# First experts taken by rank, one, two or four side by side, and the first block's attention moved under its projections

## The diff under test

*First block.* The column parameters that the start needs stand first in `cols` and are loaded alone, x comes in two halves, and the rest of `cols` follows later. The routers' weights are one dense array. The projections' order becomes gate, u, k, q; v and the pool input move into the attention loop as fillers, beside the modulation jobs, the pool branch and the conv pointwise. k is normalized with two half reciprocals; q is not normalized: the root of its 16 sums a token enters `bias_scores` as a scalar. The conv's norm stands ahead of the units. The ring has two more slots in this stage, and the modulation slabs have slots by a list. The output projection takes its first four channel tiles before the heads' norm and its last four behind it.

*First experts.* VectorE ranks the 16 experts by their load. Ranks 0 and 1 are units of one expert with 128 places, ranks 2 to 7 three units of two with 64 each, ranks 8 to 15 two units of four with 32 each. The weights are fetched by rank: SyncE waits for the order, reads an expert number from it, and loads gate and up (one slab) or down through eight slots. The units run in the second experts' form, places stationary in one, two or four column tiles, with the gathers two units ahead. The selection of a unit is built from each token's two places. A load above its places sends all experts through the serial loop, in two windows instead of one.

Of the diff the lines that are taken out are mostly left away; the functions above show them.

```diff
+UNITS1 = [(0, 1), (1, 1), (2, 2), (4, 2), (6, 2), (8, 4), (12, 4)]
...
-        ("ident", P), ("ones", P), ("ones64", P), ("before", P), ("iota", P), ("iota8", 8),
+        ("ident", P), ("ones", P), ("ones64", P), ("attn_norm_g", 8), ("c", 8), ("c_ctx", 8),
...
+COLS_EARLY = COLS.at["alibi"][0]
...
+    SLOT_OF |= {("ada", j): k for j, k in enumerate((5, 0, 1, 5, 0, 2, 1, 5, 0, 2, 3, 4))}
+    SLOT_OF |= {("out", 0): 1, ("out", 1): 5}
...
+    PLAN1 = [("gu1", 0), ("gu1", 1), ("down1", 0)]
+    for q in range(2, N_UNITS1 + 1):
+        if q < N_UNITS1:
+            PLAN1 += [("gu1", UNITS1[q][0] + c) for c in range(UNITS1[q][1])]
+        if q > 2:
+            PLAN1 += [("down1", UNITS1[q - 1][0] + c) for c in range(0, UNITS1[q - 1][1], 2)]
+    SLOT1_OF = {name: i % RING_MOE for i, name in enumerate(PLAN1)}
...
+        for t in range(NT):
+            s.dma_start(tokens(x, t), d["x"][0, t * P:(t + 1) * P, :]).then_inc(*x_in[t].mark(n=16))
+        s.dma_start(cols[:, 0:COLS_EARLY], d["cols"][:, 0:COLS_EARLY]).then_inc(*cols_in.mark(n=16))
+        for j in range(3):
+            load(("in", j), None, w1[j])
+        s.dma_start(cols[:, COLS_EARLY:], d["cols"][:, COLS_EARLY:]).then_inc(*cols_late_in.mark(n=16))
+        load(("in", 3), None, w1[3])
+        load(("in", 4), None, w1[4], KD * 256)
+        load(("ada", 0), None, d["w_ada_2"][0])
...
+        s.dma_start(w_routes, d["w_routes"]).then_inc(*params_in.mark("routers", n=16))
...
+        freed = [None, proj1.at("u", 1), proj1.at("k", 3), ada_mm.at(0), ada_mm.at(0), proj1.at("q", 3),
+                 ada_mm.at(1), ada_mm.at(1), ada_mm.at(2), ada_mm.at(2), proj1.at("v", 1), proj1.at("pin", 1)]
+        for j in range(1, 2 * n_ada):
+            load(("ada", j), freed[j], d["w_ada_2"][j])
         for nb in range(2):
+            load(("out", nb), ada_mm.at(3), d["w_out"][nb])
...
+        s.wait_ge(*order_known.at())
+        for i, (what, r) in enumerate(PLAN1):
+            k = SLOT1_OF[what, r]
+            if i < RING_MOE:
+                if before1[i] is not None:
+                    s.wait_ge(*before1[i])
+            else:
+                held, r_ = PLAN1[i - RING_MOE]
+                u_ = [q for q, (r0, n) in enumerate(UNITS1) if r_ + (held == "down1") in range(r0, r0 + n)][0]
+                s.wait_ge(*(up_mm if held == "gu1" else down_mm).at("moe1", u_))
+            for c in range(2 if what == "down1" else 1):
+                ex_ = s.value_load(moe1.order[0:1, r + c:r + c + 1].bitcast(I32), min_val=0, max_val=moe1.n_ex - 1)
+                n = moe1.ft * D if what == "down1" else SLOT
+                w = moe1.wd if what == "down1" else moe1.wg
+                s.dma_start(slots_moe1[k][:, c * n:(c + 1) * n], w[bass.ds(ex_, 1)].rearrange("o p n -> p (o n)")).then_inc(*slot1_in[k].mark(what, r + c, n=16))
...
+        for what in ("gate", "u"):
+            for n in range(2):
+                project(what, n)
+        for n in range(HA):
+            project("k", n)
         modulation(0)
+        e.wait_ge(*qk_sq.at("k", HA - 1))
+        for n in range(2):
+            take_bank(2 + n)
+            e.matmul(banks[2 + n], Call("ones64"), sq[:, n * 512:(n + 1) * 512], start=True, stop=True).then_inc(*k_sums.mark(n))
+            bank_left[2 + n] = [k_var.at(n)]
+        for n in range(HA):
+            project("q", n)
+        conv_mean()
+        e.wait_ge(*qk_sq.at("q", HA - 1))
+        take_bank(4)
+        for t in range(NT):
+            for h in range(HA):
+                m = e.matmul(banks[4][:, t * 8 + 2 * h:t * 8 + 2 * h + 2], sq[:, (HA + h) * T + t * P:(HA + h) * T + (t + 1) * P], Call("ones64")[:, 0:P:64], start=True, stop=True)
+        m.then_inc(*q_sums.mark())
+        bank_left[4] = [q_var.at()]
+        modulation(1)
+        conv_variance()
...
+        def filler(n):
+            if n == 0:
+                project_values(0)
+                conv_pointwise()
+            elif n == 1:
+                project_values(1)
+            elif n == 2:
+                project("pin", 0), project("pin", 1)
+            elif n == 3:
+                modulation(2)
+            elif n == 4:
+                modulation(3)
+            elif n == 5:
+                pool_branch()
+                modulation(4)
+            elif n == 6:
+                modulation(5)
+            elif n == 7:
+                turn_modulation()
+                o_sum(0)
...
+        e.wait_ge(*rest_out.at("pool", 1))
+        e.wait_ge(*rest_out.at("pointwise", 1))
+        for t, nb in ((0, 0), (1, 0), (0, 1), (1, 1)):
+            project_out(t, nb, (2, 3, 0, 1))
+            if (t, nb) == (0, 0):
+                o_sum(1)
         e.wait_ge(*attn_out.at(1))
+        for t in range(NT):
+            for nb in range(2):
+                project_out(t, nb, (4, 5, 6, 7)).then_inc(*out1_mm.mark(t, nb))
+                bank_left[2 * nb + t] = [x1.at(t, nb)]
...
+            def gate_up(q):
+                e.wait_ge(*gathered_v.at("moe1", q))
+                e.wait_ge(*gathered_a.at("moe1", q))
+                for c, r, cs in columns_of(q):
+                    e.wait_ge(*slot1_in[SLOT1_OF["gu1", r]].at("gu1", r))
+                b = q % 2
+                take_bank(b)
+                for k in range(KD):
+                    for c, r, cs in columns_of(q):
+                        w = as_k(slots_moe1[SLOT1_OF["gu1", r]], 2 * nf)
+                        m = e.matmul(banks[b][cs, :], moe.hgp[q % 2][:, k, cs], w[:, k, :], start=(k == 0), stop=(k == KD - 1), tile_position=(0, cs.start))
+                m.then_inc(*up_mm.mark("moe1", q))
+                bank_left[b] = [act_out.at("moe1", q)]
...
+            def down(q):
+                for c, r, cs in columns_of(q):
+                    r2 = r - r % 2
+                    e.wait_ge(*slot1_in[SLOT1_OF["down1", r2]].at("down1", r2 + 1))
+                e.wait_ge(*act_T.at("moe1", q))
+                take_bank(2, 3)
+                for nb in range(2):
                     for f_ in range(ft):
+                        for c, r, cs in columns_of(q):
+                            w = as_k(slots_moe1[SLOT1_OF["down1", r - r % 2]], D, 2 * ft)
+                            m = e.matmul(banks[2 + nb][cs, :], moe.actT[:, f_ * P + cs.start:f_ * P + cs.stop], w[:, r % 2 * ft + f_, nb * 512:(nb + 1) * 512], start=(f_ == 0), stop=(f_ == ft - 1), tile_position=(0, cs.start))
+                m.then_inc(*down_mm.mark("moe1", q))
...
+            for q in range(2):
+                gather(q, 0), gather(q, 1), turn_back(q)
+            for q in range(N_UNITS1):
+                ahead = q + 2 < N_UNITS1
+                gate_up(q)
+                if q > 0:
+                    turn_act(q - 1)
+                if ahead:
+                    gather(q + 2, 0)
+                if q > 1:
+                    scatter(q - 2)
+                if ahead:
+                    gather(q + 2, 1)
+                if q > 0:
+                    down(q - 1)
+                if ahead:
+                    turn_back(q + 2)
+            turn_act(N_UNITS1 - 1)
+            scatter(N_UNITS1 - 2)
+            down(N_UNITS1 - 1)
+            scatter(N_UNITS1 - 1)
...
-                e.tensor_tensor(s2[:, mp, 0:nk], banks[b + mp][:, 0:nk], ali[:, h, T - nk:T], ALU.add).then_inc(*biased.mark(n, mp))
+                o = blk * 8 + 2 * h + mp
+                e.scalar_tensor_tensor(s2[:, mp, 0:nk], banks[b + mp][:, 0:nk], rq[:, o:o + 1], ali[:, h, T - nk:T], ALU.mult, ALU.add).then_inc(*biased.mark(n, mp))
...
+            step(e.scalar_tensor_tensor(key, count, float(n_ex), index, ALU.mult, ALU.subtract))
+            step(e.tensor_tensor(pairs, over_experts(key, 1), over_experts(key, 2), ALU.is_gt))
+            step(e.tensor_reduce(place, pairs, AX, ALU.add))
+            step(e.tensor_tensor(pairs, over_experts(place, 1), over_experts(index, 2), ALU.is_equal))
+            step(e.tensor_tensor(pairs, pairs, over_experts(index, 1), ALU.mult))
+            step(e.tensor_reduce(picks[:, 0, :], pairs, AX, ALU.add))
+            e.tensor_copy(moe.order.bitcast(I32), picks[:, 0, :]).then_inc(*order_known.mark())
```

More of the change, by code:

```diff
@@ L224, in emit @@
     hst = small[:, 424:432]
+    rq = small[:, 432:448]
     ali = Call("alibi").rearrange("p (h k) -> p h k", h=HA)
     inv = Call("inv_count").rearrange("p (j t) -> p j t", j=2)
+    bank1 = {job: n % 2 for n, job in enumerate([(what, n) for what, count in (("gate", 2), ("u", 2), ("k", HA), ("q", HA)) for n in range(count)])}
+    bank1 |= {("v", 0): 5, ("v", 1): 7, ("pin", 0): 5, ("pin", 1): 7}
     units = [(h, blk) for h in range(HA) for blk in range(NT)]
@@ L1418, in vector_program @@
-        e.wait_ge(*v_step.last())
-        e.tensor_tensor(dd, dd, pin[:, :, PADP:end], ALU.subtract).then_inc(*pool_out.mark())
-        e.tensor_scalar(qg, C("q_norm_g"), DH ** -0.5, None, ALU.mult).then_inc(*v_step.step())
-        ms_bank = [2, 3, 4, 1]
-        for n in range(4):
-            e.wait_ge(*qk_sums.at(n))
```

(26 more changed lines are left out.)

815 lines of the change are left out of this document (429 added, 386 removed).

## What the kernel has to compute

```python
h = rms_norm(x, attn_norm_g);  z = h @ w_in
a_val, a_gate, p_in, q, k, v = split(z)
y_conv = conv_mixer(a_val, a_gate, ...)      # gated, 31-tap depthwise conv, layer norm, SiLU, pointwise
y_pool = pool_mixer(p_in, ...)               # windowed means of 2, 4, 8, 16 tokens
q, k = rms_norm per head of 64
o = diff_attention(q, k, v, lam, slopes)     # 4 heads, two score maps each, causal
x = x + concat(y_conv, y_pool, rms_norm(o) * 0.2) @ w_out
hf = rms_norm(x, ffn_norm_g)
x = x + hier_moe(hf, ...)                    # 4 groups of 4 experts, best group, best 2 experts in it
# for each expert e of 16: y += (silu(t @ w_gate[e]) * (t @ w_up[e]) * gates[:, e]) @ w_down[e]
return second_block(x, ...)                  # gated linear attention, mLSTM, 32 experts of width 512
```

## Baseline

| | us |
|---|---|
| median of 3 runs | 1652.6 (1651.35 to 1654.97) |
| the profiled execution | 1650.72 |
| its span, first to last instruction | 1648.9 |
| TensorE busy in it | 1478.8 |
| first block, to the last addition to x | 0 to 223.2 |
| routing, gathers | 223.2 to 281.1 |
| first experts | 281.1 to 469.8 |
| second block | 469.8 to 1648.9 |

### Its profile

How to read it: one execution, slowest core, us unless ns; L and a number is a source line. 1 busy time by engine, 2 the same in 40 slices (tenths; PEclk the granted TensorE clock), 3 DMA queues, 4 the chain that set the end, 5 groups by cost and what they waited for, 6 DMA issues and landing times.

```text
span 1648.9 us, 16545 instructions
## 1 busy us (share of the span) xinstructions
PE 1478.8 (90%) x6910; PEld 899.5 (55%) x6910; DVE 486.1 (29%) x1027; ACT 281.7 (17%) x569; POOL 104.6 (6%) x95
## 2 busy tenths in 40 slices
PE   6946668999959999999999898995899999999995
PEld 4714337778734666477645777864434434344331
DVE  1653323101131372263560111314121222212223
ACT  2023112000031213211221232001111111111111
POOL 0000000000002341242100000000000000000000
PEclk9979678999979999999999999996999999999998
DMA  8449220877751202222112223346799999999970
GB/s 307 181 153 402 108 102 1 301 260 258 266 192 51 103 0 102 66 88 103 51 51 102 103 92 113 106 150 254 316 419 428 425 426 427 426 428 427 426 337 27
DMA packets 31357, 353.63 MB, mean 214 GB/s; under 512 B 7308, under 2 KB 7692, under 8 KB 9008
## 3 DMA queue, kind: packets, MB, share of 16 engines
q1 hardware_dynamic: 31280, 352.53, 54.0%
HBM read 351.47 MB, written 1.05 MB: 214 GB/s over the span
## 4 chain that ended last, share of the span: by engine, by line
PE 86%; DVE 8%; ACT 2%; DMA 2%; issue 1%; SPq 0%; DVEq 0%; ACTq 0%
PE bank L715 17%; PE bank L1293 13%; PE bank L721 8%; PE bank L954 7%; PE bank L1315 7%; PE bank L1197 5%; PE bank L1269 4%; PE bank L968 3%; PE bank L1036 3%; PE bank L1327 2%; PE bank L1043 2%; PE bank L1071 2%; PE bank L1185 2%; DVE zone L1574 1%; PE bank L783 1%
## 5 line engine op out<-in xcount | busy, mean ns | idle before, releaser
L715 PE MATMUL bank<-zone,ring 128*128 128x256 f32 (+1 forms) x992 | 289.5, 454 | 1.6 <-ACT zone L1952 1.0
L715 PEld LDWEIGHTS bank<-zone,ring 128*128 128x128 f32 x992 | 190.9, 193 | 98.3 <-issue 78.3
L721 PE MATMUL bank<-ring,zone 128*128 128x512 f32 x288 | 125.9, 598 | 5.1 <-DVE small L1494 5.1
L1293 PE MATMUL bank<-ring,zone 128*64 128x512 f32 x544 | 119.2, 594 | 0.0
L954 PEld LDWEIGHTS bank<-zone,ring 128*128 128x128 f32 x1024 | 115.5, 192 | 3.4 <-issue 3.4
L954 PE MATMUL bank<-zone,ring 128*128 128x128 f32 x1024 | 115.6, 275 | 0.0
L1293 PE MATMUL bank<-zone 128*64 128x512 f32 x480 | 105.2, 593 | 0.0
L721 PEld LDWEIGHTS bank<-ring,zone 128*128 128x128 f32 x288 | 55.1, 192 | 73.6 <-issue 68.1
L1197 PE MATMUL bank<-zone,ring 128*128 128x256 f32 x384 | 84.2, 379 | 0.0
L1293 PEld LDWEIGHTS bank<-ring,zone 128*64 128x64 f32 x544 | 38.3, 137 | 74.0 <-issue 74.0
L1197 PEld LDWEIGHTS bank<-zone,ring 128*128 128x128 f32 x384 | 72.4, 190 | 9.6
(11 more groups left out here) (321 smaller groups left out, 1506.4 us busy)
## 6 DMA issues: line engine op xcount, KB each, us to landing
ring<-w_up_dram SPq DMA_DIRECT2D x32, 2048.0 KB, 10.0
ring<-w_in_dram SPq DMA_DIRECT2D x24, 2048.0 KB, 8.4
ring<-w_down_dram SPq DMA_DIRECT2D x22, 2048.0 KB, 15.1
ring<-w_gate_dram SPq DMA_DIRECT2D x18, 2048.0 KB, 11.4
zone<-w_down_dram SPq DMA_DIRECT2D x18, 2048.0 KB, 16.3
zone<-w_up_dram SPq DMA_DIRECT2D x16, 2048.0 KB, 15.5
zone<-w_gate_dram SPq DMA_DIRECT2D x14, 2048.0 KB, 12.1
ring<-w_ada_dram SPq DMA_DIRECT2D x12, 2048.0 KB, 8.8
```

Source lines behind the costliest of these rows:

```text
L715: m = e.matmul(banks[b][:, 0:n], w[:, k, j * P:(j + 1) * P], rhs(k), start=(k == 0), stop=(k == KD - 1))
L721: m = e.matmul(banks[b][:, 0:n], lhsT(k), w[:, k, 0:n], start=(k == 0), stop=(k == KD - 1))
L1293: m = e.matmul(banks[n][cs, :], moe.hgp[q % 2][:, k, cs], w[c][:, k, :], start=(k == 0), stop=(k == KD - 1), tile_position=(0, c * SLOTS))
```

## Forecast, written ahead of the run

TensorE, with holes, mostly bounds the part before 469.8 us. Span 1648.9 less 51.7 (first block) less 68.8 (routing, first experts) plus 1 (context load) gave 1529.4; with 1.8 and 1.9 around it 1533 us, range 1520 to 1560.

## Timing with the edit

New time over old: 0.933, so faster.

The changed kernel takes 1542.07 us (median; 1539.19 to 1546.84) against 1653.78 for the kernel before beside it: a ratio of 0.933, with a 95% interval of 0.931 to 0.935. Forecast were 1533 and a range of 1520 to 1560. The profiled execution took 1541.8 us with a span of 1540.0; before it was 1650.72 and 1648.9.

What follows compares the result with a forecast made beforehand.

Steps and rivals of the forecast that it cites:

- context load: After the first experts: it queues behind the second block's first slabs; 1 us added, bounds 0 to 5.
- a margin of 1 us: First experts' end: last gate and up slab lands at 148.5, wanted at 149.3; last down slab 168.1, wanted at 169.
- attention hides beside its jobs: First block's attention: fillers of 3.7 to 6.9 us each cover some 4 us of VectorE and ScalarE per unit.
- So every projection weight is there in time: First block's start: one dense router load replaces a strided one holding the queue 14 us; projection weights done near 40.
- The columns and q's normalization: First block: smaller column load starts TensorE at 17.9 instead of 20.5; q's two halves of the 12.97 us reciprocal vanish.
- the split output projection hides the heads' norm: First block's output: half of 27.5 us of records run before the attention's norm, whose 10.5 us hide behind them.
- six slabs landing until 142: Attention's end: four modulation and two output slabs, 12.6 MB, load from 110.4 until 142; last unit ends at 142.4.
- v 6.9, four modulations of 3.7: First block's attention: TensorE prices of filler jobs lying beside the units, with pin another 6.9 us.
- if second-block stages change length: Second block: instructions unchanged, so no time was given to it; a changed stage length would make the prediction fail.
- loads bind: First experts: the order comes late, so DMA sets the end; 1541 to 1560 us, chance 0.14.
- the rule of the Trainium skill: Weight loads: limit of about 358 GB/s, experts' weights 141 us instead of 118, six slabs 35 instead of 29; near 1541.
- signs for its rivals: TensorE waiting for a weight slab in units shows loads bind; for VectorE in attention, exchange paid beside fillers (1558, chance 0.11).

Runs made afterwards that it cites:

- Experiments 3 and 4: Changed kernel with ranks 8 to 15 as four pairs instead of two fours, 1575.16 us; with all sixteen experts alone, 1698.24 us.
- experiment 2: Changed kernel with expert weights loaded in a fixed order, without waiting for the ranking or reading it; 1538.3 us.
- experiment 1: Changed kernel with v, pin, four modulations and the small branches ahead of the attention, whose eight units follow bare; 1571.25 us.
- experiment 5: Changed kernel with the router weights loaded by four strided transfers instead of one dense one; 1548.53 us.
- experiments 7: Changed kernel with all columns loaded in one piece ahead of the projection weights; 1540.4 us.
- experiment 10: Changed kernel with VectorE again doing q's two reciprocals and two products, results unused; 1543.46 us.
- experiment 6: Changed kernel with ScalarE squaring one number before it waits for x, so its table loads earlier; 1544.2 us.
- experiment 12: The changed kernel run once more, unedited; 1541.4 us, second block 1173.0 us.
- experiment 9: Changed kernel with the same seven units reordered, the two fours in fourth and second last place; 1542.5 us.
- 8 and 11: Changed kernel with windowed means moved to GpSimd, 1536.7 us; and that plus early table load, reordered fours and later weighted sums, 1541.8 us.

## Afterwards

### Why the prediction was right, and where it was off

The span came out at 1540.0, and the sum said 1529.4. By its own terms:

| term | predicted | measured |
|---|---|---|
| TensorE's start | 17.9 | 18.8 |
| first block's last addition | 171.5 (51.7 saved) | 175.4 (47.8 saved) |
| first gate and up behind it | 49 | 49.1 |
| units | 128.8 | 131.6 |
| end of the experts behind that addition | 177.8 (68.8 saved) | 180.6 (66.0 saved) |
| context load | 1 more | 1.4 more (10.9 instead of 9.5) |
| second block | no change | 3.6 more |

**Experts.** The mechanism and its price were right: 7.05 to 7.08 us for four tiles (7.1 to 7.3 predicted), steps of 18.4 to 18.7 (18.7), the clock at 1.00. Experiments 3 and 4 show that it is the count of units. Of the 2.8 us that were off, 2.0 are the wait for the last four's slab, the place where the sum saw a margin of 1 us: the slab landed 151.2 us behind the first block's last addition, not 148.5, and was wanted at 149.4, as the sum had it (149.3). The wait stands in every execution with these units in this order (1.5 to 3.1 us) but that of experiment 2, where the slab came 0.8 sooner and TensorE waits for VectorE instead. Asking for that slab itself earlier was not tried.

**First block.** That attention hides beside its jobs was right (experiment 1). "So every projection weight is there in time" named the wrong weights: undoing the dense load costs 9.1 us, but by the modulation slabs behind it (experiment 5). The columns and q's normalization are worth 2.1 and 2.6 by that mark (experiments 7 and 10), though they show as 2.7 at the start and 4.7 at the first v projection: the later holes take up a part. Each is read from a single execution and lies within the spread of that mark; only the rows beside it carry it. The four can't be added up to the 47.8 us saved: the kernel before already had the modulations between its units, so that experiment 1 goes further back than it. That the split output projection hides the heads' norm is read from the chains alone: before, 11.6 us of it stood on the chain (181.7 to 193.25); now the output projection begins at 146.1, and TensorE is busy for 28.5 of the 28.6 us up to its end. What the two added ring slots are worth was not tried. The sum had the end of the attention set by six slabs landing until 142. That isn't what the trace shows: the two output slabs are asked for only behind modulation 3 (at 125.3), the four modulation slabs land by 137.3, and TensorE waits for none of them: modulation 5 starts less than half a microsecond behind the last.

The term that was mis-sized is the price of the jobs under attention. "v 6.9, four modulations of 3.7" are rows at full clock, but between them TensorE stands idle in short holes (11.7 of 71.1 us), and three of the jobs ran partly at the lower level: 1.5, 1.8 and 1.7 us more, 5.0 together. The block is 3.9 late: 1.4 when the last job ahead of the attention ends (76.1 instead of 74.7), 1.8 more up to the end of modulation 2 (113.6 instead of 110.4), most of it that v projection, 0.5 more up to the output projection and 0.2 behind it. In that third stretch the two slow modulations cost 3.5, but the sum had put the wait for six slabs there, which did not come; that these two errors nearly cancel is luck. Of the 1.4, 0.9 is the start: with three waits in front of its first instruction ScalarE loaded its table at 6.49, behind them, and not at 0.7 as before; experiment 6 puts it back there. A late start need not cost its whole length, though: in experiment 10 TensorE begins another 0.9 later and is level at 49.5, when gate, u and k are done.

**Second block.** The sum gave it nothing, and by its own words the prediction fails "if second-block stages change length". They did, by 3.6 us of 1170, in stretches of lower granted clock: 5.3 at the two dips, less the 1.7 that the kernel before lost at the third place. No instruction there was changed; whether the change brings the dips on stays open (experiment 12).

**A number is not a mechanism.** 1541 was also the near end of the rival "loads bind", and the time by the rule of the Trainium skill, page "DMA: Bandwidth & Descriptors", section "Where 436 GB/s comes from". Neither holds. The experts' slabs moved at 428 GB/s in 208 to 225, above the 358 of that page of the Trainium skill; the queue then stood empty from 257 to 273, and fetching the first slabs earlier is worth 0.9 us. The prediction's own signs for its rivals did show, but small: 2.0 us of TensorE's waiting for a slab in the units, and 2.8 for VectorE in the attention, at unit 3, where the sum had put the windowed means. Of the 10.6 us between sum and span, 2.0 are loads and 8.6 lower granted clock (5.0 and 3.6); the other terms, of both signs, cancel. That rival is only just avoided, though: experiment 9 brings it in by the order of the units alone.

### What to carry to other kernels

Price an expert stage by its steps on TensorE, and put narrow experts side by side until the step count no longer falls; then check that the units which need most weights come where lighter ones have let loads run ahead. After taking a wait away, look for a second path that ends within a microsecond of it: here both edits that shortened TensorE's way through the attention (8 and 11) met the modulation slabs. Give jobs that lie among short holes a price at a lower clock as well.

### What was not expected of the hardware

The same 64 records of 256 columns took 3.59 or 5.3 to 5.4 us in one execution, by the granted clock of the stretch (1.00 or 0.67). A second block of the same instructions took 1167.8 to 1177.3 us over the kernels run here, in a few groups rather than evenly spread. One strided load of a router held SyncE's queue for 14.0 us in the kernel before and for 20.6 in experiment 5. GpSimd needed 9.4 us (107.3 to 116.7) for the nine steps that take VectorE 5.2 (109.0 to 114.2).
